# First mixer's entry: constants reordered, the norm split in token halves, and the first projection block run chunk by chunk

## What was changed

The identity is loaded ahead of the conditioning vectors, and six tables are issued by GpSimd instead of ScalarE. The context has a semaphore of its own. ScalarE takes the squares before the T5 copy. VectorE modulates the sequence half of every chunk and ScalarE the context half. The first weight unit lands in two halves, and both units of the block are split chunk by chunk. TensorE turns the chunks in pairs and runs the first unit chunk by chunk over all token tiles, with the conditioning units between; nine products of `ones` are added after the T5 product.

```diff
@@ -770,6 +781,11 @@
         def _(sp):
             def load_unit(n):
                 ap, a = units[n]
+                if n == A00:
+                    dst = raw_unit(n).rearrange("p (a n) -> p a n", a=a)
+                    sp.dma_start(dst[:, 0:2, :], ap[:, 0:2, :]).then_inc(sem("first_half_landed"), 16)
+                    sp.dma_start(dst[:, 2:4, :], ap[:, 2:4, :]).then_inc(raw_landed(n)[0], 16)
+                    return
...
@@ -822,8 +838,8 @@
 
             for n in range(NS):
                 if n == 2:
-                    for tokens, src in ((slice(0, TT), A["x"]), (slice(TT, 2 * TT), A["ctx"])):
-                        sp.dma_start(xs[:, tokens, :], src[0].rearrange("(t p) d -> p t d", p=P)).then_inc(sem("x_landed"), 16)
+                    for tokens, src, name in ((slice(0, TT), A["x"], "x_landed"), (slice(TT, 2 * TT), A["ctx"], "ctx_landed")):
+                        sp.dma_start(xs[:, tokens, :], src[0].rearrange("(t p) d -> p t d", p=P)).then_inc(sem(name), 16)
                 if n == step_unit("b_in", 5, 0):
...
@@ -891,15 +907,9 @@
                     (V_MIX, A["mixer_norm_2"].rearrange("l (c p) -> (l c) p", p=P)),
                     (V_FFN, A["ffn_norm_2"].rearrange("l (c p) -> (l c) p", p=P)),
                     (V_FINAL, A["final_norm_g"].rearrange("(c p) -> c p", p=P))]
+            load(ident[:], A["keep"], "ident_landed")
             for r0, src in rows:
                 load(vec[r0:r0 + src.shape[0], :], src, "vectors_landed")
-            load(ident[:], A["keep"], "constants_landed")
-            load(spread, A["spread"], "spread_landed")
-            load(work[:, 1, 0:4 * HD], A["once"], "constants_landed")
-            load(work[0:BUCKETS, 2, 0:T5W], A["onehot"], "t5_landed")
-            load(work[0:BUCKETS, 3, 0:HEADS], A["rel_bias_2"], "t5_landed")
-            load(qk_g[:, 0, :], bass.AP(A["a_q_norm_g"].tensor, 0, [[0, P], [1, HD]]), "qk_gain_landed")
-            load(qk_g[:, 1, :], bass.AP(A["a_k_norm_g"].tensor, 0, [[0, P], [1, HD]]), "qk_gain_landed")
 
             def split(upto):
...
@@ -921,7 +941,13 @@
                 nc.scalar.activation(silu_c[:, :, s, 2 * s:2 * s + 2].rearrange("p c w -> p w c"),
                                      vec_t[:, V_C:V_C + 2 * CH].rearrange("p (w c) -> p w c", w=2),
                                      ACT.Silu).then_inc(sem("silu_c_ready"), 1)
-            act.wait_ge(sem("t5_rows"), 1)
+            for t in range(4):
+                act.wait_ge(sem("x_landed" if t < TT else "ctx_landed"), 16)
+                if t:
+                    act.wait_ge(*reached("n0", "squares", t))
+                nc.scalar.activation(prob[:, 1:3, :].rearrange("p a n -> p (a n)"), xs[:, t, :], ACT.Square,
+                                     accum_out=stat[:, t:t + 1]).then_inc(stage_sem["squares"], 1)
+            act.wait_ge(sem("first_turned"), 2)
             nc.scalar.activation(prob[0:HEADS, 0, 0:TOK], bank[7][0:HEADS, 0:TOK], ACT.Copy).then_inc(sem("t5_copied"), 1)
             act.wait_ge(sem("t5_copied"), 1)
...
@@ -1121,15 +1147,29 @@
                             nc.scalar.activation(weight_slot(i), weight_slot(i), ACT.Exp).then_inc(stage_sem["prob"], 1)
                     split(units_by(st, j))
 
-            norm_squares("n0", 4, lambda t: (sem("x_landed"), 32))
+            def context_chunk(c):
+
+                act.wait_ge(*reached("n0", "transposed", c // 2 + 1))
+                act.wait_ge(sem("gain_ready"), c // 4 + 1)
+                if c >= 2:
+                    act.wait_ge(*reached("n0", "h_lo", c - 1))
+                nc.scalar.activation(work[:, c % 2, TOK:2 * TOK], first_turned_place(c, 1), ACT.Identity,
+                                     bias=mod[:, 0, c, 1:2], scale=gain[:, 0, c, 1:2]).then_inc(sem("h_full_odd"), 1)
+                act.wait_ge(sem("h_full_odd"), c + 1)
+                act.wait_ge(*reached("n0", "h_full", c + 1))
+                nc.scalar.activation(h_hi[:, c, :], work[:, c % 2, :], ACT.Copy).then_inc(stage_sem["h_hi"], 1)
+
             keep_mod_row(0)
-            split(unit_at["a_in", 0, 0] + 1)
-
-            def second_half():
-                keep_mod_row(1)
-                split(unit_at["a_in", 0, 1] + 1)
-
-            norm("n0", 4, None, None, second_half)
+            split_chunk(A00, 0)
+            for c in range(4):
+                context_chunk(c)
+                if c < 3:
+                    split_chunk(A00, c + 1)
+            keep_mod_row(1)
+            for c in range(4):
+                split_chunk(A01, c)
+            for c in range(4, CH):
+                context_chunk(c)
             act.wait_ge(sem("t5_rows_stored"), 16)
 
...
@@ -1348,18 +1388,18 @@
             nc.vector.memset(minus_half[:], -0.5).then_inc(sem("cleared"), 1)
 
             nc.vector.memset(prob[0:HEADS, 0, TOK:T5W], NEG).then_inc(sem("cleared"), 1)
-            dve.wait_ge(sem("vec_turned"), 1)
+            dve.wait_ge(sem("first_turned"), 1)
             nc.vector.tensor_copy(vec_t[:], bank[6][:, 0:NVEC]).then_inc(sem("vec_t_ready"), 1)
             dve.wait_ge(sem("vec_t_ready"), 1)
-            dve.wait_ge(sem("constants_landed"), 32)
-            dve.wait_ge(sem("qk_gain_landed"), 32)
+            dve.wait_ge(sem("ident_landed"), 16)
+            dve.wait_ge(sem("qk_gain_landed"), 48)
             nc.vector.tensor_copy(future[:, 0:P], eye)
-            nc.vector.tensor_copy(future[:, P:2 * P], negstrict).then_inc(sem("future_ready"), 1)
+            nc.vector.tensor_copy(future[:, P:2 * P], negstrict).then_inc(sem("constants_ready"), 1)
             dve.wait_ge(sem("cleared"), 4)
-            dve.wait_ge(sem("spread_landed"), 16)
+            dve.wait_ge(sem("tables_landed"), 48)
             for r in range(4):
                 last = nc.vector.tensor_scalar(gate_sel[:, r, :], ones[:, 0:P], spread[:, r:r + 1], None, ALU.mult)
...
             nc.vector.tensor_tensor(mix_gain[:], vec_t[:, V_MIX:V_MIX + CH], vec_t[:, V_FINAL:V_FINAL + CH], ALU.mult)\
-              .then_inc(sem("mix_gain_ready"), 1)
+              .then_inc(sem("constants_ready"), 1)
+            def low_chunk(m, c):
+
+                n = splits_before(m)
+                if c < 3:
+                    dve.wait_ge(sem("hi_chunk_ready"), 3 * n + c + 1)
+                else:
+                    dve.wait_ge(hi_ready, n + 1)
+                ins = nc.vector.tensor_tensor(chunk_of(w_lo, m, c), raw_unit(m)[:, c * 512:(c + 1) * 512],
+                                              chunk_of(w_hi, m, c).bitcast(F32), ALU.subtract)
+                ins.then_inc(sem("lo_chunk_ready") if c < 3 else lo_ready, 1)
+                state["split"] = m + 1
+
+            def sequence_chunk(c):
+
+                dve.wait_ge(*reached("n0", "transposed", c // 2 + 1))
+                if c >= 2:
+                    dve.wait_ge(*reached("n0", "h_lo", c - 1))
+                nc.vector.tensor_scalar(work[:, c % 2, 0:TOK], first_turned_place(c, 0), gain[:, 0, c, 0:1],
+                                        mod[:, 0, c, 0:1], ALU.mult, ALU.add).then_inc(stage_sem["h_full"], 1)
+
+            def low_tokens(c):
+
+                dve.wait_ge(*reached("n0", "h_hi", c + 1))
+                dve.wait_ge(*reached("n0", "h_full", c + 1))
+                nc.vector.tensor_tensor(h_lo[:, c, :], work[:, c % 2, :], h_hi[:, c, :].bitcast(F32),
+                                        ALU.subtract).then_inc(stage_sem["h_lo"], 1)
+
             norm_diag("n0", 4)
             add_mod_bias(0)
             gains(0, 0)
-
-            def second_half():
-                split(unit_at["a_in", 0, 1] + 1)
-                add_mod_bias(1)
-                gains(0, 1)
-
-
-            norm("n0", 4, lambda c, w: gain[:, 0, c, w:w + 1], lambda c, w: mod[:, 0, c, w:w + 1], None, second_half,
-                 lambda: split(unit_at["a_in", 0, 0] + 1))
+            for c in range(4):
+                sequence_chunk(c)
+                low_chunk(A00, c)
+                low_tokens(c)
+            add_mod_bias(1)
+            gains(0, 1)
+            sequence_chunk(4)
+            for c in range(4):
+                low_chunk(A01, c)
+                if c == 1:
+                    low_tokens(4)
+            for c in range(5, CH):
+                sequence_chunk(c)
+                low_tokens(c)
             for cb in range(5):
                 split(beyond(unit_at["a_in", cb, 1], 1))
...
@@ -2062,6 +2134,12 @@
                 nc.gpsimd.tensor_tensor(stat[:, 8 + c:8 + c + tiles], stat[:, 4 + c:4 + c + tiles], minus_half[:, 0:tiles], ALU.pow)\
                   .then_inc(stage_sem["root"], 1)
 
+            pool.dma_start(work[0:BUCKETS, 2, 0:T5W], A["onehot"]).then_inc(sem("tables_landed"), 16)
+            pool.dma_start(work[0:BUCKETS, 3, 0:HEADS], A["rel_bias_2"]).then_inc(sem("tables_landed"), 16)
+            pool.dma_start(work[:, 1, 0:4 * HD], A["once"]).then_inc(sem("qk_gain_landed"), 16)
```

(146 more changed lines are left out.)

## The program it belongs to

```python
mod_x = (silu_c @ w_mod[i] + b_mod[i])[:, None, :]       # conditioning of the sequence
mod_c = silu_cc @ w_mod[i] + b_mod[i]                    # conditioning of the context
sh_x, sc_x, g_x = jnp.split(mod_x, 3, axis=-1)
sh_c, sc_c, g_c = jnp.split(mod_c, 3, axis=-1)
hx = rms_norm(x, norm_g[i]) * (1.0 + sc_x) + sh_x        # x: 1 x 256 x 1024
hc = rms_norm(ctx, norm_g[i]) * (1.0 + sc_c) + sh_c      # ctx: 1 x 256 x 1024
yx, yc = gqa_axial_mixer(hx, hc, a_w_in[ia], ...)        # i = 0

def gqa_axial_mixer(hx, hc, w_in, q_g, k_g, w_out, cos, sin, need_ctx_out):
    px = hx @ w_in                                       # w_in: 1024 x 2560
    ...                                                  # q, k, v, z for sequence and context
```

## The kernel as it stood

| | us |
|---|---|
| median of 3 runs | 1797.74 (1796.43 to 1799.08) |
| span of the profiled execution | 1794.0 |
| TensorE busy in the span | 1706.6 (95%) |
| VectorE, ScalarE busy | 701.4 (39%), 522.5 (29%) |
| TensorE busy from 0 to 10, 10 to 20, 20 to 30, 30 to 40 us | 0.00, 5.29, 7.96, 9.46 |
| TensorE busy from 40 to 50, 50 to 60, 60 to 70 us | 10.00, 9.59, 10.00 |
| share of the DMA engines in use from 0 to 10, 10 to 20, 20 to 30, 30 to 40 us | 0.82, 0.97, 1.05, 1.05 |

### Its profile

The page is one execution under the profiler, slowest core; times in us unless marked ns, Lnnn a source line. Parts: engine busy times, 40 slices in busy tenths (PEclk is TensorE's granted clock), DMA queues, the critical chain, the costliest instruction groups (busy, mean ns, idle before and its releaser), DMA issues.

```text
span 1794.0 us, 38835 instructions
## 1 busy us (share of the span) xinstructions
PE 1706.6 (95%) x17029; PEld 1071.1 (60%) x17029; DVE 701.4 (39%) x1207; ACT 522.5 (29%) x916; POOL 56.2 (3%) x54
## 2 busy tenths in 40 slices
PE   6999999999989999999999999999999999998876
PEld 3776677896668778888876344434535353442313
DVE  3673864335776766666675111011011111110011
ACT  3435844334565655445453000000000000000001
POOL 0120000010200000000000000000000000000000
PEclk9999999999999999999998999999999999999999
DMA  9453035554424745555559999999999999999995
GB/s 340 141 209 120 2 119 204 142 159 95 83 72 162 192 141 188 188 192 189 180 195 396 425 408 399 423 424 425 423 426 423 425 423 425 425 423 426 423 426 226
DMA packets 152399, 498.13 MB, mean 278 GB/s; under 512 B 27624, under 2 KB 54672, under 8 KB 121520
## 3 DMA queue, kind: packets, MB, share of 16 engines
q1 hardware_dynamic: 150272, 491.85, 71.7%
q0 software_dynamic: 912, 3.31, 0.6%
q10 hardware_dynamic: 1056, 0.57, 0.1%
HBM read 494.62 MB, written 1.07 MB: 276 GB/s over the span
## 4 chain that ended last, share of the span: by engine, by line
issue 48%; PE 40%; DVE 6%; ACT 4%; POOL 1%; DMA 0%; ACTq 0%; POOLq 0%; DVEq 0%
PE bank L2124 8%; PE bank L2126 8%; PE bank L2125 8%; PE bank L2622 3%; PE bank L2319 2%; PE bank L2623 2%; DVE w_lo L1329 1%; ACT w_hi L914 1%; PE bank L2368 1%; PE bank L2354 1%; PE bank L2148 1%; PE bank L2182 1%; PE bank L2251 1%; PE bank L2400 1%; PE bank L2469 1%
## 5 line engine op out<-in xcount | busy, mean ns | idle before, releaser
L1329 DVE TENSOR_TENSOR w_lo<-raw,w_hi 128x2048 fp32r<-128x2048 f32 x97 | 221.0, 2289 | 168.3 <-ACT w_hi L914 168.3
L914 ACT ACTIVATE w_hi<-raw 128x2048 fp32r<-128x2048 f32 x98 | 185.8, 1908 | 128.8 <-PE bank L2126 86.1
L1989 DVE TENSOR_TENSOR act_s<-act_s,bank 128x384 f32<-128x384 f32 (+1 forms) x40 | 22.7, 617 | 419.9 <-PE bank L2736 419.9
L2124 PE MATMUL bank<-h_both,w_hi 128*128 128x256 f32 (+1 forms) x480 | 153.2, 319 | 2.9 <-DVE w_lo L1329 2.8
L2736 PE MATMUL bank<-ring_top,xe 128*32 128x512 f32 (+1 forms) x1440 | 144.7, 546 | 5.9 <-DMA ring_top<-in_e_w 5.4
L2125 PE MATMUL bank<-h_both,w_hi 128*128 128x256 f32 (+1 forms) x480 | 150.3, 313 | 0.0
L2126 PE MATMUL bank<-h_both,w_lo 128*128 128x256 f32 (+1 forms) x480 | 150.2, 313 | 0.0
L2736 PE MATMUL bank<-ring_h,xe 128*32 128x512 f32 (+1 forms) x1280 | 125.8, 540 | 4.7 <-DMA ring_h<-in_e_w 4.7
L1277 ACT ACTIVATE act_s<-bank 128x384 f32<-128x384 f32 (+1 forms) x40 | 19.1, 543 | 367.6 <-PE bank L2736 367.6
L2622 PE MATMUL bank<-h_both,w_hi 128*128 128x512 f32 x352 | 123.3, 394 | 1.0 <-DVE w_lo L1329 1.0
L2124 PE MATMUL bank<-w_hi,h_both 128*128 128x512 f32 x288 | 115.1, 400 | 0.4 <-DVE h_both L1456 0.4
(11 more groups left out here) (352 smaller groups left out, 2482.2 us busy)
## 6 DMA issues: line engine op xcount, KB each, us to landing
ring_w<-in_e_w SPq DMA_DIRECT2D x72, 1024.0 KB, 25.4
ring_top<-in_e_w SPq DMA_DIRECT2D x56, 1024.0 KB, 23.9
ring_h<-in_e_w SPq DMA_DIRECT2D x40, 1024.0 KB, 22.9
raw<-in_w SPq DMA_DIRECT2D x33, 1024.0 KB, 5.2
ring_low<-in_e_w SPq DMA_DIRECT2D x32, 1024.0 KB, 21.8
raw<-in_w_qkv SPq DMA_DIRECT2D x24, 1024.0 KB, 5.1
ring_top<-in_e_w SPq DMA_DIRECT2D x32, 768.0 KB, 24.1
ring_h<-in_e_w SPq DMA_DIRECT2D x32, 768.0 KB, 23.0
```

Of the source, the lines that this page charges most:

```text
L914: nc.scalar.activation(w_hi[:, split_slot(m), :], raw_unit(m), ACT.Copy).then_inc(hi_ready, 1)
L1329: nc.vector.tensor_tensor(w_lo[:, split_slot(m), :], raw_unit(m), w_hi[:, split_slot(m), :].bitcast(F32), ALU.subtract).then_inc(lo_ready, 1)
L1989: ins = nc.vector.tensor_tensor(act_s[:, t, 0:width], act_s[:, t, 0:width], bank[3 + t][:, 0:width], ALU.mult)
L2124: nc.tensor.matmul(out_, a_hi, b_hi, start=start, stop=False)
```

## Expected

TensorE was taken to bound the kernel from the first product on; 29.4 + 28.3 + 3.0 - 0.4 gave a block end of 60.3 us against 61.6, 1.3 us gained and perhaps 0.5 more: 1796.0 us, range 1793.2 to 1798.6.

## Timing with the edit

New time over old: 1.0033, so close to no change.

The kernel became slower: 1801.56 us median (1799.68 to 1806.42, 18 runs) against 1796.19 us (1794.47 to 1799.08, 18 runs), a ratio of 1.0033 with a 95% interval of 1.0027 to 1.0040. The profiled execution took 1802.86 us and has a span of 1800.8 us.

The account below looks back on a forecast made before the run.

Parts of the forecast that it names:

- the diagonals at about 21 us: Norm, VectorE: with the squares freed of the T5 copy, the diagonals, written from 23.70 us before, are there at about 21.
- the first product near 29.4 us: TensorE's entry to the first projection block: the first product starts near 29.4 us, 3.9 us earlier than before.
- the idle time of 2.6 us: Ahead of the first product: TensorE idles about 2.6 us during bias, gain, modulation, high part and low part.
- the tables could land late on GpSimd's queue: Entry: late tables, with dummies on a cold engine, push the turning past 25 us and the kernel ends slower, about 1800.5 us.
- the unit read at 21.61 us: Entry: the conditioning unit used at 21.61 us was waited for and stays the floor of the conditioning row.
- the sum behind the first product: First block: from the first product at 29.4 us, 28.3 + 3.0 - 0.4 us to a repeated end at 60.3 against 61.6.
- 3.0 us for the chunks turned later: First block, TensorE: only four chunks turned before the first product instead of seven, so 3 us of turning come back later.
- less 0.4: First block, TensorE: the gap of 0.4 us at 52.6 us goes.
- half a microsecond: First block: perhaps 0.5 us more gained from a smoother chunk chain.
- the nine products: Entry, TensorE: the nine dummy products end before 21 us and cost nothing if the clock has warmed.
- The forecast's losing case: Entry: late tables and dummies on a cold engine push turning past 25 us, about 1800.5 us; slower by over 0.2%: 0.07.
- what is gained in the block reaches the end: After the first block: TensorE stays full, so bringing the block's end forward, 1.3 us gained, should reach the kernel's end.

## Review

### Why the prediction was wrong

The forecast was 1796.0 us with a range to 1798.6; the kernel took 1801.56, a ratio of 1.0033 (1.0027 to 1.0040).

**The main cause.** The rework of the norm and of the first block loses the time, not the new entry by itself: with the new order of loads, squares and first conditioning units in front of the old norm and block, the kernel took 1795.97 us, a ratio of 1.0000 (0.9991 to 1.0009). In the reworked order the block's last chunk of normalised tokens is ready later, although the first product starts 3.48 us earlier: its high part starts at 56.10 us instead of 51.16, 4.94 us later. That lateness is what arrives behind the block. In six profiled kernels with the reworked block this chunk was 2.95 to 5.52 us late, and TensorE began the attention's scores, over 100 us further on, 2.42 to 4.99 us late, each time 0.51 to 0.53 us less than the chunk.

The largest single part of it in the change's profile is the clock. The rework starts the products right behind the first conditioning row, and so puts a wait of 2.69 us into TensorE's work. The granted clock falls to 0.50 (1.2 of 2.4 GHz) in it, and the first twelve products take 5.26 us instead of 2.92. The other parts are steps that now stand ahead of the second conditioning row, which the last chunks need: a turned pair (1.87 us), the twelve products of the second chunk (2.96 us) and six of the third (1.58 us). The row is copied out of its bank 15.47 us after the first product, where it was kept 6.60 us after it.

What the clock is worth over many runs is less sure. With that wait filled by five products of ones, the kernel took 1800.20 us, a ratio of 1.0016 (1.0007 to 1.0025): about half of the loss is gone by the ratios, a quarter by the medians (3.9 us left of 5.4). In the profile of that kernel the clock stayed at 1.00 and the stretch from first product to end of block shrank from 34.70 to 32.15 us, but its start was slow, and the end of the block came only 0.2 us earlier.

**Right: the start.** The forecast had the diagonals at about 21 us and the first product near 29.4 us. They came at 21.3 (20.42 + 0.88) and 29.84 us, and the idle time of 2.6 us ahead of the product was 2.69. That the tables could land late on GpSimd's queue did not happen either: the product that makes the position table ran at 15.32 us. That the unit read at 21.61 us before the change was waited for holds too, though its row shows no wait: its weight load had waited 1.3 us for the landing. The forecast time itself lies close to the 1796.19 us of the kernel before only because it was reckoned down from the three runs then known, with a median of 1797.74.

**Wrong: the sum behind the first product.** The forecast kept the old 28.3 us from first product to end of block and added 3.0 us for the chunks turned later, less 0.4, that is 30.9. Measured: 34.70 us, 6.4 more than before. This is the step that failed. 2.3 us are the low clock; 2.8 us are the turning (1.87 + 1.70 us for two pairs, where one chunk took 0.81 us), as forecast; the rest, 1.3 us, are mostly stops of TensorE before the last three token chunks, where the forecast had hoped to gain half a microsecond. The forecast counted the 2.6 us of waiting as idle time alone and took the clock after it for granted, since the rows of before show 1.00 throughout. Those rows, however, have no wait of that length in that place.

**Wrong in part: the nine products.** These products of ones were forecast to cost nothing if the clock had warmed. It had in the change's profile (4.15 us for all). In three of the five profiles that have them together with the reworked block it had not (5.71 to 5.96 us), and the first product came at 32.1 to 32.4 us instead of 29.8. The forecast's losing case had such a slow start, but as a rare one, with late tables and a turning pushed past 25 us; it came without either, with the turning at 23.6 to 23.9 us. Taking the nine out doesn't help (1801.80 us, a ratio of 1.0028): in the profile the clock then falls in the idle 2.83 us that they had filled. The new order has TensorE start at 12 us, long before there is steady work. Of its six profiles three have a slow start and the other three a fall in the wait before the first product; none escaped both. The old order starts its conditioning units at 16.53 us and has its first product at 33.32 us even so.

The Trainium skill, "TensorE: Matmul & The Clock Gate", section "What's actually happening", says that the window of the monitor behind the clock runs freely and is not reset when a kernel starts, so that the point of the change varies, by 500 ns either way. The traces agree in kind: with the same code up to there the nine products take 4.15 us in one profile and 5.96 in another, and in the same 2.7 us of waiting the clock fell in three profiles and not in a fourth. The size is larger here: the first product alone moves by 2.2 us (29.84 and 32.06 us).

**Wrong: what is gained in the block reaches the end.** The forecast took TensorE's work as the only limit after the block. VectorE's chain, which makes the q and k rows ready for the attention, is another one. It follows the last token chunk, with ScalarE's rounding of two weight units and the first evacuation of q between, and is 4.95 us late with it, against 2.9 us for TensorE itself. TensorE then waits 1.26 us for a q row at 93.38 us. The product order makes the difference: after the last chunk is ready, 30 products are left in the chunk-by-chunk order (7.02 us) and 39 in the old one (9.06 us), so TensorE comes to the q row sooner than the chain does. The wait stayed, at 1.08 to 1.24 us, in all five variants of the rework: 1.15 us with the second weight unit split ahead of the gains, and 1.16 us with the conditioning units moved forward, where the second row was copied out at 40.47 us instead of 45.31. No run gave the last unit its old order back, so that this would remove the wait is a reading of the traces and not a measurement.

**Open: the later fall.** Near 175 us, at the entry of the attention, the change's trace has a second fall that costs 1.36 us. The two waits there, 1.4 and 0.82 us, are those of before. Of the eight kernels profiled once each, four show it and four do not, and the old one is among those that do not. How often each kernel meets it can't be told from single profiles, so its share of the 5.4 us is not known.

### What to carry to other kernels

When a step is brought forward until it stands directly behind a chain of small dependent steps, count the wait not only as idle time but also as the chance of a lower TensorE clock for the work after it; here a wait of 2.7 us cost another 2.3 in the profile. An earlier start is worth something only if the engine then has work without a break: the old order entered later, with more turned chunks in hand, and ended the block earlier. And before moving TensorE's steps, look for the piece that other engines hand over last, here the last token chunk, and count the work that is left behind it on each side: that chunk came 5 us later, VectorE's chain with it, and part of the price was paid as a wait 29 us after the block.

### What the runs showed that was not expected

- The granted clock fell within 2.69 us of idle TensorE in three profiles (the change, the second weight unit split ahead, the nine products left out), with the last also within an idle 2.83 us further ahead, and stayed through 2.70 us in one. With 0.43 us left idle it stayed in both.
- The start at the low level ends at different points of the same code: the product for the position table takes 0.81 us in the profile of the change and 1.46 us with the wait filled, with nothing changed ahead of it. Single profiles with the same code up to the first product differ by 2.2 us there, and only many runs compare such kernels.
- The column of the granted clock did not show that slow start: it reads 1.00 where eighteen records of the nine products take 5.96 us instead of 4.15. Durations of equal matmuls show it.
- Six profiles agree to 0.04 us on the distance from the last token chunk's high part to the end of the block (8.44 to 8.48 us), although their starts and clocks differ.
- Leaving nine idle-time products out changed nothing that the runs can tell (1.0028 against 1.0033), though the first product stood at 30.38 us without them, 0.5 us later than in the profiles with a fast start and about 2 us earlier than in those with a slow one.
